# Branch output matrix W_o by seven products of blocks in place of eight

## The edit

`mixed` is cut into four blocks (two halves of the tokens by two of the columns), W_o into four blocks as well, and the product is formed from seven products of sums of blocks (Winograd's form of Strassen's method), as W_down already is. A unit `wo` has 12 matmuls and there are 14 in each layer. W_o is loaded into the buffers of W_down's blocks; four of the operands on the weight side come from transfers that add one block to another. On the activation side VectorE forms the sums (the difference `mixed_diff` during the branches, three more in `ws`), ScalarE rounds each (`wh`) and VectorE takes its low part (`wl`). Two of the seven results go through ScalarE copies (`wc`) into SBUF; VectorE adds results to each other or into x (`wr`, `wf`); two sums go into the right half of x by transfers that add (`x_right_added`). Some tiles move to other places in SBUF. The lists behind V7 keep their order but for a few words. The core of the diff:

```diff
-TOKEN_KINDS = ("kva", "sq", "gv", "gr", "wa", "wb")
+TOKEN_KINDS = ("kva", "sq", "gv", "gr")
+BLOCK_KINDS = ("wo", "dn")
+W_PRODUCT = (0, 4, 1, 2, 5, 6, 3)
+W_PLACE = [W_PRODUCT.index(i) for i in range(PRODUCTS)]
+USES = QUARTERS + 1
 PAIRS = 2
-W_O = [f"{kind}{i}" for kind in ("wa", "wb") for i in range(4)]
+W_O = [f"wo{i}" for i in range(PRODUCTS * PAIRS)]
...
-PE_LATE = """wa0 wa1 wa2 wa3 wb0.01 V0 V1 V2 V3 wb0.23 wb1 wb2 wb3 up0.0 V4 V5 V6 V7 up1.0 up2.0 up3.0 up0.1 up1.1 up2.1 up3.1 up4
...
-ACT_LATE = """+wa3 +wb0 +wb1 V0 +wb2 +wb3 +up0 V1 +up1 V2 V3 sq0 +up2 +up3 V4 sq1 sq2 V5 sq3 V6 V7 +up4 rl0 hh0 rl1 +up5 hh1 +up6
...
-DVE_LATE = """+wa3 +wb0 ra0 ra1 ra2 +wb1 ra3 +wb2 +wb3 V0 V1 V2 +up0 rb0 rb1 +up1 V3 rb2 rb3 +up2 +up3 V4 V5 V6 V7 +up4 RM +up5 hl0
-hl1 df0 +up6 +up7 su0 +dn0 hl2 dl0 sl0 +dn1 su1 su2 sl1 hl3 sl2 +dn2 hl4 +dn3 +dn4 rs0 rs1 su3 sl3 +dn5 +dn6 rs2 hl5
...
+PE_LATE = """wo0 wo1 wo2 wo3 wo4 wo5 wo6 wo7 wo8 wo9 wo10 wo11 wo12 V0 V1 V2 V3 wo13 up0.0 V4 V5 V6 V7 up1.0 up2.0 up3.0 up0.1
...
+ACT_LATE = """+wo3 +wo4 +wo5 wc0 wc1 wh1 +wo6 wh2 wc2 wc3 +wo7 +wo8 +wo9 +wo10 wh3 +wo11 +wo12 +wo13 +up0 V0 +up1 V1 +up2 V2 V3 sq0
+V4 V5 V6 +up3 sq2 V7 sq1 +up4 rl0 rl1 sq3 hh0 +up5 rl2 +up6 hh1 +up7 rl3 +dn0 rl4 +dn1 hh2 rl5 sh0 hh3 dh0 rl6 sh1 hh4
...
+DVE_LATE = """+wo3 ws +wo4 +wo5 wl1 wl2 +wo6 +wo7 +wo8 wr5 wr4 +wo9 wr6 wr7 wf1 +wo10 wf0 wr8 wr9 +wo11 wl3 +wo12 wf4 wr10 wr11
++wo13 +up0 V0 V1 wr12 V2 V3 wr13 +up1 +up2 +up3 V4 V5 V6 V7 +up4 +up5 hl0 +up6 RM +up7 +dn0 df0 su0 hl1 +dn1 hl2 su1
+sl0 dl0 su2 hl3 sl1 sl2 +dn2 hl4 +dn3 +dn4 rs0 rs1 su3 sl3 +dn5 +dn6 rs2 hl5 rs3 +dn7 rs5 +dn8 rs4 hl6 +dn9 hl7 rs7
...
+    elif _kind == "wo":
+        if _i % 2 == 0:
+            ACC_BANKS[f"w{_i // 2}"] = [0, 1] if _i // 2 % 2 == 0 else [2, 3]
...
+        ws = [(at("mixed_diff_lo", 92, [BK, 2 * P], f32r)[:], at("mixed_diff_hi", 68, [BK, SEQ], f32r)[:, :, 0:2 * P]),
+              (at("mixed_s2_lo", 72, [BK, SEQ], f32r)[:, :, 0:2 * P], at("mixed_s2_hi", 56, [BK, SEQ], f32r)[:, :, 0:2 * P]),
+              (at("mixed_s4_lo", 76, [BK, SEQ], f32r)[:, :, 0:2 * P], at("mixed_s4_hi", 68, [BK, SEQ], f32r)[:, :, 2 * P:]),
+              (at("mixed_s1_lo", 72, [BK, SEQ], f32r)[:, :, 2 * P:], at("mixed_s1_hi", 56, [BK, SEQ], f32r)[:, :, 2 * P:])]
+        m11, m12, m21, m22 = (mixed[:, BK * half:BK * half + BK, 2 * P * row:2 * P * row + 2 * P] for row in range(2) for half in range(2))
+        mixed_diff = at("mixed_diff", 92, [BK, 2 * P])[:]
+        ws_sum = (mixed_diff, m11, m12, m21)
...
+                def blocks_in(use, pair, w):
+                    sp.wait_ge(down_free[pair], l * USES + use + 1)
+                    block = w.rearrange("(h k p) n -> k p h n", h=2, p=P)
+                    for k in range(2):
+                        sp.dma_start(down[pair][:, k], block[2 * pair + k]).then_inc(down_full[pair], 16)
+
...
+                        if g == 1:
+                            blocks_in(0, half, w_o[l])
...
-                for u in W_O[::2]:
-                    kind, i = step_of(u)
-                    load(l, u, rows(w_o, l, i * 2 * P, BK, SEQ * (kind == "wb"), SEQ), raw4[SLAB[u] % 2][:])
...
-                    ready, first = ((hid_ready, 8 * n), (hid_ready, 8 * n + 4), (sums_ready, 4 * n), (sums_ready, 4 * n),
-                                    (diff_ready, 4 * n), (sums_ready, 4 * n), (hid_ready, 8 * n + 4))[i]
-                    pe.wait_ge(ready, first + 2 * pair + 2)
+                    if kind == "wo" and i in (0, 1, 6):
+                        pe.wait_ge(mx_ready, l * 8 + 2 * pair + 2 + (4 if i else 0))
+                    elif kind == "wo":
+                        pe.wait_ge(ws_ready, l * 4 + {4: 1, 2: 2, 5: 3, 3: 4}[i])
+                    else:
+                        ready, first = ((hid_ready, 8 * n), (hid_ready, 8 * n + 4), (sums_ready, 4 * n), (sums_ready, 4 * n),
+                                        (diff_ready, 4 * n), (sums_ready, 4 * n), (hid_ready, 8 * n + 4))[i]
+                        pe.wait_ge(ready, first + 2 * pair + 2)
...
+                        if kind == "wo" and i in (0, 1, 6):
+                            at_y = BK * (i != 0) + k, (s22 if i == 6 else s)
+                            left = [z[:, at_y[0], at_y[1]] for z in (yh, yl)]
+                        elif kind == "wo":
+                            left = [ws[{4: 0, 2: 1, 5: 2, 3: 3}[i]][z][:, k, s] for z in (1, 0)]
+                        else:
+                            left = [(h11[z][:, k, s], h2[z][:, k, s], hs[z][:, k, 1, s], hs[z][:, k, 0, s], hd[z][:, k, s],
...
-                    if kind in ("wa", "wb"):
-                        token_unit(l, word, yh, yl, pieces, mx_ready, lambda k: l * 8 + k + 1)
-                    elif kind == "V":
...
+            def sum_high(l, i):
+
+                act.wait_ge(ws_val, l * 4 + (4 if i else 1))
+                nc.scalar.activation(ws[i][1], ws_sum[i], ACT.Copy, scale=0.5).then_inc(ws_hi, 1)
...
+                            if i == 8 * N_BRANCH - 1:
+                                act.wait_ge(unit_done, unit_at(l, f"br{i}") + 1 + UNIT_CREDIT)
+                                sum_high(l, 0)
...
+                    elif kind == "wh":
+                        sum_high(l, i)
+                    elif kind == "wc":
+                        a, free = tile_ready(act, l, f"w{W_PLACE[4 if i // 2 else 0]}", i % 2)
+                        g = gsum[3 if i // 2 else 0][:, i % 2, :]
+                        nc.scalar.activation(g, a[:], ACT.Copy).then_inc(free, 1)
+                        nc.scalar.drain().then_inc(wg_ready, 1)
...
+                    if use == 0:
+                        pool.wait_ge(g_full, 3 * l + 1)
+                        pool.dma_start(x_tok[:, 2:4, SEQ:], gsum[3][:], accum_op=ALU.add).then_inc(x_right_added, 16)
+                        pool.wait_ge(g_full, 3 * l + 3)
+                        pool.dma_start(x_tok[:, 0:2, SEQ:], gsum[1][:], accum_op=ALU.add).then_inc(x_right_added, 16)
...
+                for pair in range(PAIRS):
+                    V.drain().then_inc(down_free[pair], 1)
...
+                def sum_low(i):
+
+                    dve.wait_ge(ws_hi, l * 4 + i + 1)
+                    V.scalar_tensor_tensor(out=ws[i][0], in0=ws_sum[i], scalar=0.5, in1=ws[i][1].bitcast(f32),
+                                           op0=ALU.mult, op1=ALU.subtract).then_inc(ws_ready, 1)
...
+                                if i % 8 == BK - 1:
+                                    V.tensor_tensor(mixed_diff, m21, m11, ALU.subtract).then_inc(ws_val, 1)
+                                if i == 8 * N_BRANCH - 1:
+                                    sum_low(0)
...
+                def into_x(row, t, half, part, op=ALU.add):
+                    x_at = x_tok[:, 2 * row + t, half * SEQ:(half + 1) * SEQ]
+                    return V.tensor_tensor(x_at, x_at, part, op)
+
+                def branch_sums(place, t):
+
+                    i = W_PRODUCT[place]
+                    g1, g6, _, g7 = (g[:, t, :] for g in gsum)
+                    a, free = tile_ready(dve, l, f"w{place}", t)
+                    if i == 2:
+                        dve.wait_ge(wg_ready, l * 4 + 2)
+                        V.tensor_tensor(g6, a[:], g1, ALU.subtract).then_inc(free, 1)
+                    elif i == 5:
+                        V.tensor_tensor(g6, g6, a[:], ALU.add).then_inc(free, 1)
+                        V.drain().then_inc(g_full, 1)
+                    elif i == 3:
+                        dve.wait_ge(x_right_added, 32 * (l + 1))
+                        into_x(0, t, 1, a[:])
+                        into_x(1, t, 1, a[:]).then_inc(free, 1)
+                        V.drain().then_inc(x_upd, 2)
+                    else:
+                        row, half = {1: (0, 0), 6: (1, 0)}[i]
+                        into_x(row, t, half, a[:]).then_inc(free, 1)
+                        if i == 6:
+                            V.drain().then_inc(x_upd, 1)
+
+                def branch_fold(i):
+
+                    g1, g6, _, g7 = (g[:] for g in gsum)
+                    if i == 1:
+                        dve.wait_ge(wg_ready, l * 4 + 4)
+                        V.tensor_tensor(g7, g7, g6, ALU.add).then_inc(g_full, 1)
+                    else:
+                        if i == 0:
+                            dve.wait_ge(wg_ready, l * 4 + 2)
+                        row, half, part, op = {0: (0, 0, g1, ALU.add), 4: (1, 0, g7, ALU.subtract)}[i]
+                        for t in range(2):
+                            into_x(row, t, half, part[:, t, :], op)
+                        if i == 0:
+                            V.drain().then_inc(x_upd, 2)
+
...
+                            if u.startswith("wo") and i >= 12 or u.startswith("dn") and i % 14 >= 12 and i < 14 * (QUARTERS - 1):
...
-                    elif kind in ("ra", "rb"):
-                        half = int(kind == "rb")
-                        a, free = tile_ready(dve, l, ("wa", "wb")[half], i)
```

(149 more changed lines are left out.)

6 lines of the change are left out of this document (removed).

## The computation

```python
for l in range(DEPTH):
    u = rms_norm(x, norm1_w[l])
    proj = u @ w_in[l]
    ...
    branch = jnp.einsum('bsgc,gcd->bsgd', ybr, w_branch[l])
    gate = jax.nn.sigmoid(gates.reshape(Bsz, S, N_BRANCHES, D))
    mixed = jnp.sum(gate * branch, axis=2)
    x = x + mixed @ w_o[l]
    h = rms_norm(x, norm2_w[l])
    x = x + jnp.square(jax.nn.relu(h @ w_up[l])) @ w_down[l]
```

## The kernel as it stood

| | |
|---|---|
| time, median of 3 | 1584.03 us (1583.65 to 1584.17) |
| the profiled execution's own time | 1583.98 us |
| its span in the profile | 1582.2 us |
| TensorE (PE) busy | 1566.7 us, 99% |
| VectorE (DVE) busy | 999.1 us, 63% |
| ScalarE (ACT) busy | 743.7 us, 47% |
| GpSimd (POOL) busy | 77.8 us, 5% |
| transfers, mean | 118 GB/s |
| granted TensorE clock, mean | 0.998 of full speed |

### One profiled run, no edit

How to read it: one execution, slowest core, us unless ns; L and a number is a source line. 1 busy time by engine, 2 the same in 40 slices (tenths; PEclk the granted TensorE clock), 3 DMA queues, 4 the chain that set the end, 5 groups by cost and what they waited for, 6 DMA issues and landing times.

```text
span 1582.2 us, 21199 instructions
## 1 busy us (share of the span) xinstructions
PE 1566.7 (99%) x7528; PEld 1284.2 (81%) x7528; DVE 999.1 (63%) x1449; ACT 743.7 (47%) x1131; POOL 77.8 (5%) x68
## 2 busy tenths in 40 slices
PE   8999999999999999999999999999999999999998
PEld 7877778888888888888787777788888888888886
DVE  5577774554456657586866777655455476665778
ACT  5547552323346364546445566432232463636362
POOL 0000000000001011111100000000000010101010
PEclk9999999999999999999999999999999999999999
DMA  7321222332265655747323212133322756655553
GB/s 229 109 81 54 84 77 81 105 108 94 92 212 112 170 146 145 175 109 206 62 81 96 92 54 80 54 101 112 107 80 80 239 107 173 146 172 135 137 130 93
DMA packets 126729, 186.79 MB, mean 118 GB/s; under 512 B 6144, under 2 KB 82464, under 8 KB 126624
## 3 DMA queue, kind: packets, MB, share of 16 engines
q1 hardware_dynamic: 108496, 151.27, 29.0%
q0 software_dynamic: 17408, 33.56, 12.8%
q10 hardware_dynamic: 720, 0.61, 0.1%
HBM read 166.54 MB, written 2.10 MB: 107 GB/s over the span
## 4 chain that ended last, share of the span: by engine, by line
PE 90%; DVE 6%; DVEq 1%; ACT 1%; issue 1%; DMA 0%; ACTq 0%
PE acc L542 19%; PE acc L544 19%; PE acc L543 19%; PE acc L593 5%; PE acc L595 5%; PE acc L594 5%; PE acc L564 4%; PE acc L566 4%; PE acc L565 4%; DVE wl_rows L1081 2%; DVE x_tokens L1434 1%; PE bank L730 1%; PE bank L749 1%; PE bank L741 1%; DVE product_sums L1456 1%
## 5 line engine op out<-in xcount | busy, mean ns | idle before, releaser
L542 PE MATMUL acc<-uh,wh 128*128 128x512 f32 x1152 | 453.5, 394 | 4.1 <-DVEq L1175 3.8
L544 PE MATMUL acc<-uh,wl 128*128 128x512 f32 x1152 | 449.7, 390 | 0.0
L543 PE MATMUL acc<-ul,wh 128*128 128x512 f32 x1152 | 449.6, 390 | 0.0
L542 PEld LDWEIGHTS acc<-uh,wh 128*128 128x128 f32 x1152 | 217.0, 188 | 54.5 <-issue 5.0
L544 PEld LDWEIGHTS acc<-uh,wl 128*128 128x128 f32 x1152 | 216.9, 188 | 45.7
L543 PEld LDWEIGHTS acc<-ul,wh 128*128 128x128 f32 x1152 | 217.1, 188 | 44.2
L1081 DVE TENSOR_TENSOR wl<-raw,wh 128x1024 fp32r<-128x1024 f32 x142 | 174.0, 1225 | 93.8 <-ACT wh L824 81.6
L824 ACT ACTIVATE wh<-raw 128x1024 fp32r<-128x1024 f32 x142 | 150.5, 1060 | 157.3 <-PE acc L544 101.6
L824 ACT ACTIVATE wh_rows<-raw_down 128x1024 fp32r<-128x1024 f32 x112 | 118.9, 1062 | 110.3 <-PE acc L595 92.2
L1081 DVE TENSOR_TENSOR wl_rows<-raw_down,wh_rows 128x1024 fp32r<-128x1024 f32 x112 | 137.2, 1225 | 20.9 <-ACT wh_rows L824 10.9
L1111 DVE TENSOR_TENSOR gate_tanh<-acc,rsqrt_rows 128x512 f32<-128x512 f32 x48 | 33.2, 691 | 116.3 <-PE acc L544 116.1
(11 more groups left out here) (229 smaller groups left out, 2433.6 us busy)
## 6 DMA issues: line engine op xcount, KB each, us to landing
raw<-in_w_in_dram SPq DMA_DIRECT2D x39, 1024.0 KB, 5.2
raw<-in_w_up_dram SPq DMA_DIRECT2D x32, 1024.0 KB, 5.9
raw_down<-in_w_down_dram SPq DMA_DIRECT2D x32, 1024.0 KB, 8.8
raw_down<-raw_down POOLq DMA_DIRECT2D x32, 512.0 KB, 5.4
raw_down<-in_w_down_dram POOLq DMA_DIRECT2D x32, 512.0 KB, 6.2
raw_branch<-in_w_in_dram SPq DMA_DIRECT2D x12, 1024.0 KB, 5.0
raw_branch<-in_w_branch_dram SPq DMA_DIRECT2D x12, 1024.0 KB, 5.0
raw_branch<-in_w_o_dram SPq DMA_DIRECT2D x8, 1024.0 KB, 5.1
```

The source lines that it names most:

```text
L542: nc.tensor.matmul(a[:], wh[slot][:, k, :], right_h, start=at_k == 0, stop=False)
L543: nc.tensor.matmul(a[:], wh[slot][:, k, :], right_l, start=False, stop=False)
L544: last = nc.tensor.matmul(a[:], wl[slot][:, k, :], right_h, start=False, stop=at_k == n - 1)
```

## Timing with the edit

The kernel needs nearly the same time, 0.14% more.

The changed kernel takes 1586.16 us, median of 20 runs (1585.58 to 1587.15), against 1584.03 for the kernel before. The ratio is 1.0014, with a 95% interval of 1.0008 to 1.0021: slower by about 2.1 us, clear of noise but small. TensorE has 48 matmuls less to run, and the kernel is no faster.

A forecast was written before the change was run, and what follows sets the result against it. TensorE bounds the kernel, but VectorE becomes the bound around W_o: the 10.4 us of saved matmuls (1573.6 us without waits) turn into waits, and each layer ends about 1.5 us later, +3 us or a little less: 1586.5 us, range 1581 to 1591.5.

The forecast's parts named there:

- Without new waits the 24 matmuls per layer are worth 5.2 us: W_o: 168 matmuls per layer instead of 192 save 10.4 us in all, giving 1573.6 us if nothing else waits.
- VectorE's list becomes the bound: W_o: units halve to 2.6 us, each still needing a 1.27 us VectorE split, so saved matmuls become waits.
- Its list takes 45.9 us: Layer 0, from 420.12: VectorE operations of 26.7, 15.8 and 3.4 us; V4 at about 466.0, before 464.4; 1.5 us lost per layer.
- The transfers into the right half of x: End of W_o: issued near 450, they land after about 5.4 us, ahead of the last products.
- Elsewhere TensorE stays busy: Outside W_o: the lists are unchanged and TensorE stays busy; no size given.
- gaps that might be shorter on VectorE: VectorE's list around W_o: shorter gaps would make the loss a little less than 3 us.
- The strongest way to the other side: W_o: VectorE uses idle slots, TensorE waits 1 to 2 us per layer; 1577 us; faster by over 0.2% given 0.17.

## Afterwards

### Why the prediction was right

The forecast was 1586.5 us, some 2.5 us slower than before; measured were 1586.16 us against 1584.03, 2.1 us slower. The main cause: the change moves W_o's bound from TensorE to VectorE. It takes 24 matmuls from TensorE in each layer, 5.45 us at 0.227 us each, and gives VectorE some 20 us (25.96 us busy before, 45.91 after, in the 52 us around W_o of layer 0). VectorE had room on average (63% of the span), but not that much in this stretch. TensorE now stops five times per layer for it, and W_o with what hangs on it takes 51.22 us in place of 49.69 in layer 0 (first matmul of W_o to first matmul of up1, the first unit of W_up behind the transposes V4 to V7) and 50.88 in place of 49.69 in layer 1. The two differences, 1.53 and 1.19 us, make up the 2.1 us with 0.6 us of small shifts elsewhere the other way. With nearly all of VectorE's new operations cut to a few columns, and every instruction, wait and transfer kept, the kernel took 1574.66 us in place of 1586.16.

Point by point:

- **Without new waits the 24 matmuls per layer are worth 5.2 us, 1573.6 us in all: right.** With VectorE's work cut short the kernel came to 1574.66 us. The size of one matmul was a little low: starts of successive matmuls are 0.227 us apart (422.85, 423.08, 423.30 in the timeline of TensorE), and not 0.217, which came from counting 46 records in a stretch of 10 us. With records of 0.39 us each, those that reach over an edge are counted too.
- **VectorE's list becomes the bound, and V4, the first transpose that needs all of x, starts when VectorE has added the last product into x: right.** VectorE was busy or between two operations from 420.08 to 467.42, and V4 started at 467.62. With the three subtractions that form sums of `mixed` moved one place down its list, it idled 0.79 us for ScalarE in layer 0, and V4 came 0.77 us later.
- **Its list takes 45.9 us, so V4 at 466.0, against 464.4 before; 1.5 us lost per layer: the difference was right, both ends were not.** V4 started at 467.62 after and 466.06 before, each 1.6 us later than worked out. Before, the 204 matmuls ahead of V4 were each 0.01 us longer than counted, 2.0 us in all, and the transposes V0 to V3 some 0.3 us shorter. After, the list took 47.3 us, 1.4 us more. Its 21 operations of 128x1024 took 1.32 us each from start to start, 27.7 us and not 26.7: the 1.27 us of the forecast is half of a record of 2.54 us that holds two operations of 1.23 but only one gap between them, and the step in it is 1.31. The four norm parts took 1.0 us each with their gaps, not 0.85; the 20 operations of 128x512 took 0.78, nearly the 0.79 counted. Two like errors cancelled in the difference, which is luck.
- **The transfers into the right half of x, issued near 450, land ahead of the last products: right.** They were issued at 446.43 and 450.90 and landed in 5.0 us, and VectorE first needed them at 462.60. Of the transfers that form weight sums the forecast said nothing; without these eight per layer the time was 1586.36 us, unchanged.
- **Elsewhere TensorE stays busy: right, but for 0.6 us.** From 470 to 1200 us it is busy for 726.94 us, before for 726.87. Still, from up1 of layer 0 to the first matmul of W_o in layer 1 the kernel took 0.24 us less than before, and from up1 of layer 1 to the end 0.44 less; the cause stays open. The forecast took 3 us down to 2.5 for gaps that might be shorter on VectorE. They were longer: W_o cost 2.7 us in the two layers, and the total is 2.1 through these 0.6 us, which the forecast had put at nothing.
- **The strongest way to the other side, a gain of 7 us** if VectorE's idle slots took up the work, did not come: no such slots were left. From 420 to 468 us VectorE idled for at most 0.44 us at a time, 4.0 us in the 19 gaps that the timeline marks and 5.7 us with those too short to be marked (busy 42.27 of 48 us).

The idle time that the trace marks on TensorE explains less than was lost. It adds up to 5.25 us in layer 0, while 5.45 us of saved matmuls were lost and 1.53 us beyond, 6.98 us. The rest has two parts. A stop costs more than its marked idle time: the matmuls before and after the first stop start at 423.30 and 424.69, 1.16 us more than the usual step where the trace counts 1.00 us idle, because the idle time is counted from the end of a record of 0.39 us, 0.16 us after the next start was due; and the step after it is 0.34 us in place of 0.227. That is about 0.3 us per stop, 1.4 us for five. And V0 started at 457.79, 0.53 us after the matmul ahead of it, 0.30 more than the step, and the trace marks none of it as idle; in the kernel before it followed in 0.23. VectorE's addition into the left half of x, begun at 456.91, had ended at 457.60, so V0 too was probably held by VectorE.

What the order of the list could still give is open. One move was tried, the three subtractions behind the split of W_o's fifth unit (wo4) and not ahead of it: the kernel took 1587.89 us, because the stop ahead of that unit moved to the next two, wo5 and wo6, and VectorE idled some 0.79 us per layer for ScalarE. Of the 4.0 us in the gaps marked on VectorE in the changed kernel, all but one of 0.44 us are gaps of 0.16 to 0.26 us ahead of single operations, so other orders seem to have little to gain as long as the same 45 operations stand ahead of V4. No other order was run, and none with some of that work given to another engine.

### What to carry to other kernels

Seven products in place of eight trade a bounding engine's matmuls for additions and splits elsewhere: price both in the stretch where they run, not by an engine's share of the span. Lay the list of the engine that takes the work end to end from where it enters the stretch to the value that the next stage needs, with a gap ahead of every operation that waits; if that is longer than what the bounding engine has left, the gain turns into waits, and the one reordering run here only moved them. Where starts of instructions are in the timeline, take rates from their steps and not from counts in a window or from half of a record that holds two.

### What was not expected of the hardware

A stop of TensorE cost about 0.3 us beyond the idle time that the trace marks: 0.16 us through the way idle time is counted, and some 0.1 us in the step behind the first matmul (above). So short stops weigh more than the sum of their marked idle times; measure them from start to start. Between 420 and 468 us, 17 operations of VectorE had 0.16 to 0.26 us of idle time ahead of them with no releaser that the trace shows.
